# A hybrid block on eight cores: the values' second projection half moved to later slots, and convolutions in halves

## The chip, the cores and the metric

The kernel runs on one Trainium2 chip, on 8 cores at once. Each core works alone on the sequence up to its own 128 tokens, with all the weights, and the cores exchange nothing. The time of a run is that of the slowest core, in device microseconds. Each core has TensorE (PE) for matmuls, VectorE (DVE), ScalarE (ACT), GpSimd (POOL), and SyncE (SP), which here only issues DMAs. The engines run their own instruction streams in order and meet at semaphores.

## The reference, cut

One block of a network with a gated delta rule beside a sparse attention, 1024 tokens of width 1024, 8 heads of 128. The change lies in the first half, of which this is computed for each head:

```python
proj = h @ w_in[l]
qkv = causal_dwconv_silu(jnp.concatenate([qa, ka, va], axis=-1), conv_w[l])   # 4 taps
qa, ka = l2norm(qa) * GDN_DK ** -0.5, l2norm(ka)
decay = jnp.cumsum(g, axis=-1)
gamma = jnp.exp(jnp.where(causal, decay[..., :, None] - decay[..., None, :], -jnp.inf))
a_mat = jnp.where(strict, jnp.einsum('bhnid,bhnjd->bhnij', kb, k) * gamma, 0.0)
rhs = jnp.concatenate([v * beta[..., None], kb * jnp.exp(decay)[..., None]], axis=-1)
sol = lax.linalg.triangular_solve(a_mat + eye, rhs, left_side=True, lower=True)
...
_, o = lax.scan(step, S0, xs)       # the recurrence over blocks of tokens
```

The gate columns za, ga and the modulation gate are further products of the same h with weights ("fills" below).

## The kernel before

Four phases follow one another: the front (normalisation and small projections), the attention, the delta rule (`phase_delta`, from about 243 us of the span to about 655), and the merge. Only `phase_delta` changes.

Its order is written by hand in **slots**, 24 to a head. Each engine runs a loop over the slots (TensorE in steps of two) and does in each slot what is due for every head that is under way; u is the slot counted from the head's own start, and a head lives for 102 slots, so that four or five heads overlap. A slot is no clock: an engine moves on when its waits allow it. In a slot the recurrence of older heads comes first on VectorE and ScalarE; on TensorE the projection comes first, then the fills, the recurrence, and the rest, oldest head first.

The steps of head h that matter here:

- **Projection** (`project`, TensorE): key in two halves of 512 tokens (slots 0 to 3, 4 to 7), values in two (8 to 11, 12 to 15), query for 132 tokens only (20 to 23); weights and tokens are split in two 16-bit parts, three matmuls for each of 8 pieces of depth, a quarter of them (6 matmuls) a slot. Two PSUM banks take the halves in turn.
- **Eviction** (`evict`, ScalarE, L1215 and L1219): copies a half to `raw` and starts the convolution with its last tap. Slots 3, 7, 11, 15 and 23.
- **Convolution** (`convolve`, VectorE, L1326): three more taps, each one instruction over all 1024 tokens: key in slots 8, 9 and 10, values in 17, 19 and 22, query (128 tokens) in 23 to 25. Then Silu (`smooth`, ScalarE, L1224) in slots 11, 24 and 26.
- **System** in slots 12 to 15: TensorE multiplies the keys with each other (`products`, L1536); VectorE takes their lengths (`lengths`, L1338), the scales (`scales`, L1355) and the blocks of the triangular system (`system`, L1371).
- **Substitution**: SP writes the 16x16 diagonal blocks to memory (L1103) and reads them back spread over the partitions (L1109); GpSimd inverts them in 15 pairs of steps (`substitute`, L1150 and L1152), begun in slot 16.
- **The inverse is put together** from slot 31 on: `expand` (VectorE, L1396 to L1403) waits for the end of the substitution; then TensorE and VectorE alternate in slots 34 to 44 (`middle16` L1576, the x16 product L1474, `outer16` L1585, and so on). Slot 31 is slot 7 of the next head, so that `expand` of head h stands on VectorE ahead of the key convolution of head h+1.
- **Recurrence** from slot 44 on: 8 blocks in three steps, TensorE to VectorE or ScalarE and back (L1621, L1414, L1626, L1247, L1645, L1423).
- **Weights** of the next pieces: SP loads 512 KB (`load`, L1094; slots 6, 14, 22), ScalarE casts the high part (`cast`, L1263; slots 4, 12, 20), and VectorE (slots 5 and 21) or GpSimd (slot 13) takes the remainder (`rest`, L1084).
- **Fills** in heads 0 to 2: 8 matmuls of 32-bit weights from a ring, one a slot in slots 14 to 21 (L1660); in slot 22 ScalarE empties their bank (L1307) and SP loads the next two MB of the ring (`stream`, L138).

Of the kernel before, what the change touches and what calls it, by code (L numbers as in the profile page):

```python
# [23 lines left out]
P = 128  # L24
T = 1024
# [4 lines left out]
H = 8  # L30
# [945 lines left out]
def phase_delta(nc, g):  # L976
# [6 lines left out]
    with ExitStack() as ctx:  # L983
# [74 lines left out]
        STEP = {START[n] + (k if n <= BESIDE else k + k * (SPREAD - KD) // KD): (n, k) for n in range(len(FILL)) for k in range(KD)}  # L1058
        FILL_BANK = [0 if n < BESIDE else (n - BESIDE) % 2 for n in range(len(FILL))]
# [132 lines left out]
        def _(act):  # L1192
            def evict(h, j):
                nn, half = divmod(j, 2)
                m = 3 * h + nn
                if nn == 2 and half == 0:
                    return
                act.wait_ge(proj, 6 * h + j + 1)
                if half == 0 or nn == 2:
                    if m == 0:  # L1200
                        act.wait_ge(pad, 1)
                    if m >= 2:
                        act.wait_ge(conv, 3 * (m - 1))
                    if nn == 0 and h >= 4:
                        act.wait_ge(ks[h % 2], before(h - 4, 7) + 7)
                    elif nn == 1 and h >= 2:
                        act.wait_ge(vt, 2 * (h - 1))
                    elif nn == 2 and h >= 3:
                        act.wait_ge(tr[(h - 3) % 2], before(h - 3, 8) + 8)
                tap = h + 24 * (CONV_K - 1) + 8 * ORDER[nn]  # L1210
                if nn == 2:
                    nc.scalar.copy(raw[:, m % 2, PAD:PAD + QW], bank(1)[:, 0:QW]).then_inc(raw_ok, 1)
                    y, came = qy[:, h % 3], bank(1)[:, PAD:QW]
                else:
                    nc.scalar.copy(raw[:, m % 2, PAD + half * BANK:PAD + (half + 1) * BANK], bank(j % 2)).then_inc(raw_ok, 1)  # L1215
                    cols = slice(half * BANK, (half + 1) * BANK)
                    y, came = (ky[:, h % 4, cols], vy[:, h % 2, cols])[nn], bank(j % 2)

                nc.scalar.activation(y, came, ACT.Copy, scale=taps[:, tap:tap + 1]).then_inc(raw_ok, 3 if nn == 1 and half else 1)  # L1219

            def smooth(h, nn):
                y = (ky[:, h % 4], vy[:, h % 2], qy[:, h % 3])[nn]
                act.wait_ge(conv, 9 * h + 3 * nn + 3)
                nc.scalar.activation(y, y, ACT.Silu).then_inc(silu, 1)  # L1224

            def decay(h):
# [38 lines left out]
            for slot in range(END):  # L1265
# [7 lines left out]
                for h in heads(slot):  # L1273
                    u = slot - SLOTS * h
                    if u == 42:
                        act.wait_ge(xm, 3 * h + 3)
                        act.wait_ge(tx, 3 * h + 2)
                        nc.scalar.copy(x64, short(2)[64:128]).then_inc(x_ok, 1)
                    if u == 38:
                        act.wait_ge(xm, 3 * h + 2)  # L1280
                        act.wait_ge(tx, 3 * h + 1)
                        nc.scalar.copy(x32[odd(0)], edges(0, 0, odd(0)))
                        nc.scalar.copy(x32[odd(1)], edges(1, 0, odd(1))).then_inc(x_ok, 1)
                    if u == 31:
                        square_q(h)
                    if u == 12:
                        decay(h)
                    if u == 24:
                        root(h)
                    if u in (11, 24, 26):  # L1290
                        smooth(h, (11, 24, 26).index(u))
                    if u % 4 == 3 and u < SLOTS:
                        evict(h, u // 4)
                if slot % 8 == 4 and 3 <= slot // 8 + 2 < PIECES:
                    cast(slot // 8 + 2)
                if slot == NORM + 1:
                    act.wait_ge(mean, 2)
# [12 lines left out]
        def _(dve):  # L1310
# [118 lines left out]
            for slot in range(END):  # L1429
# [7 lines left out]
                for h in heads(slot):  # L1437
# [62 lines left out]
                if slot == NORM + 2:  # L1500
                    dve.wait_ge(root_ok, 1)
                    nc.vector.reciprocal(rstd[:, early], rstd[:, early]).then_inc(rstd_ok, 1)
                if slot % 8 == 5 and 3 <= slot // 8 + 2 < PIECES and not by_pool(slot // 8 + 2):
                    rest(nc.vector, dve, slot // 8 + 2)

        @block.tensor
        def _(pe):
            mm = nc.tensor.matmul

            def project(slot):  # L1510
                m, half, quarter = slot // 8, slot // 4 % 2, slot % 4
                if m >= PIECES:
                    return
                n = 2 * m + half
                if m % 3 == 2 and half == 0:
                    return
                if quarter == 0:
                    pe.wait_ge(w_ready, m + 1)
                    if n >= 2:
                        pe.wait_ge(raw_ok, 2 * (n - 1))  # L1520
                    if m % 3 == 0 and 1 <= m // 3 <= BESIDE:
                        filled(pe, m // 3 - 1)
                cols = slice(T - QW, T) if m % 3 == 2 else slice(half * BANK, (half + 1) * BANK)
                for k in (2 * quarter, 2 * quarter + 1):
                    last = three(nc.tensor, bank(half)[:, 0:cols.stop - cols.start], w_hi[:, m % 3, k], w_lo[:, m % 3, k],
                                 g.h_hi[:, k, cols], g.h_lo[:, k, cols], k == 0, k == KD - 1)
                if quarter == 3:
                    last.then_inc(proj, 2 if m % 3 == 2 else 1)

            def products(h, half):  # L1530
                pe.wait_ge(silu, 3 * h + 1)
# [115 lines left out]
            def fill(slot):  # L1647
                if slot not in STEP:
                    return
                n, k = STEP[slot]  # L1650
                if k == 0:

                    pe.wait_ge(raw_ok, 12 * n + 6 if n < BESIDE else 4 * PIECES)
                    if n >= BESIDE + 2:
                        filled(pe, n - 2)
                s = 2 * CHUNK[FILL[n]] + k // HALF_K
                if k % HALF_K == 0:
                    half_here(pe, g, s)
                rows = g.sc_col[:, k:k + 1].broadcast_to([P, P]) if FILL[n].startswith("gate") else g.h_own[:, k]
                last = mm(bank(FILL_BANK[n]), rows, g.ring[:, s % RING, k % HALF_K], start=(k == 0), stop=(k == KD - 1))  # L1660
                if k % HALF_K == HALF_K - 1:
                    last.then_inc(g.own_used, 1)

            def turn_outputs():

# [249 lines left out]
```

## Time and profile before

| | us |
|---|---|
| median of 3 runs | 693.94 (692.40 to 706.63) |
| the profiled execution | 693.62 |
| its span, core 1 (the slowest) | 691.8 |
| spans of the other cores | 680.8 to 686.7 |
| busy on core 1: TensorE | 604.2 (87%) |
| VectorE | 406.9 (59%) |
| ScalarE | 274.6 (40%) |
| GpSimd | 185.5 (27%) |

Busy times are unions of instructions on an engine. A busy TensorE isn't TensorE at its peak, since its matmuls overlap. In rows of a timeline the first number is the start in us from the span's start, the second the duration; the bracket at the end gives the engine's idle time before the instruction and what ended it. "x8" are that many alike, merged.

### The profile page before, as it was taken

The numbers are of one execution on the slowest core, as the hardware profiler recorded it, in microseconds if no ns is written. First come the engines' busy times: TensorE is split into PE (matmuls) and PEld (weight loads), VectorE is DVE, ScalarE is ACT, GpSimd is POOL, SyncE is SP. The second block draws the span as 40 slices with busy tenths as digits, with TensorE's granted clock in tenths as the row PEclk, the third lists the DMA queues.
The fourth block names the chain that finished last, engine by engine and source line by source line (L and its number), as shares of the span: only waits on it lengthen the run. The fifth ranks groups of instructions, "written<-read, shape, count | busy, mean of one in ns | idle before, by whom it ended". The sixth has DMA issues, their size and how long they took to land. (4 is left out here: it accounts for less than half of the span.)

```text
span 691.8 us, 11427 instructions; the slowest of 8 cores (680.8 to 691.8 us)
## 1 busy us (share of the span) xinstructions
PE 604.2 (87%) x4434; PEld 381.5 (55%) x4434; DVE 406.9 (59%) x868; ACT 274.6 (40%) x458; POOL 185.5 (27%) x304
## 2 busy tenths in 40 slices
PE   0698889999998899698999989899898998599775
PEld 0366338754687345355566665676656766375432
DVE  2467689997443027076476694956949569243222
ACT  4345503682442026244444445454355434223210
POOL 0101000481200024514634246342353330501000
PEclk9969999999999999979999999989999799889978
DMA  8989255349100521723525223140242300515360
GB/s 237 301 287 306 106 161 207 140 147 335 51 31 1 181 98 36 210 93 77 172 64 167 81 82 106 64 124 2 80 108 63 95 2 12 175 63 182 122 213 30
DMA packets 29734, 86.72 MB, mean 125 GB/s; under 512 B 11656, under 2 KB 13168, under 8 KB 23408
## 3 DMA queue, kind: packets, MB, share of 16 engines
q1 hardware_dynamic: 29680, 85.99, 39.3%
q8 instruction: 35, 0.57, 0.3%
q14 instruction: 19, 0.16, 0.1%
HBM read 84.88 MB, written 1.09 MB: 124 GB/s over the span
## 5 line engine op out<-in xcount | busy, mean ns | idle before, releaser
L113 PE MATMUL ps<-g_h_hi,g_w_hi 128*128 128x512 f16 (+2 forms) x368 | 131.8, 364 | 8.4 <-ACT g_late L1307 3.5
L114 PE MATMUL ps<-g_h_lo,g_w_hi 128*128 128x512 f16 (+2 forms) x368 | 131.9, 364 | 0.0
L115 PE MATMUL ps<-g_h_hi,g_w_lo 128*128 128x512 f16 (+2 forms) x368 | 131.7, 363 | 0.0
L1150 POOL TENSOR_TENSOR c_base<-g_late,c_base 128x120 f32<-128x120 f32 (+14 forms) x120 | 45.7, 381 | 101.4 <-DMA g_late<-diagonal_blocks 91.2
L1247 ACT ACTIVATE c_n_sb<-ps,c_s_neg 128x128 f32<-128x128 f32 x56 | 20.6, 367 | 101.9 <-PE ps L1626 90.1
L113 PEld LDWEIGHTS ps<-g_h_hi,g_w_hi 128*128 128x128 f16 (+1 forms) x368 | 37.6, 102 | 42.4 <-issue 11.8
L115 PEld LDWEIGHTS ps<-g_h_hi,g_w_lo 128*128 128x128 bf16 (+1 forms) x368 | 37.6, 102 | 37.6 <-issue 3.7
L114 PEld LDWEIGHTS ps<-g_h_lo,g_w_hi 128*128 128x128 f16 (+1 forms) x368 | 37.5, 102 | 31.4 <-issue 4.1
L1152 POOL TENSOR_TENSOR c_base<-c_base 128x120 f32<-128x120 f32 (+14 forms) x120 | 41.3, 344 | 9.4
L1414 DVE SCALAR_TENSOR_TENSOR c_r_sb<-ps,g_decays,c_vs 128x128 f32<-128x128 f32 x56 | 19.4, 347 | 36.8 <-PE ps L1621 36.5
L1084 POOL TENSOR_TENSOR g_w_lo<-g_w,g_w_hi 128x1024 bf16<-128x1024 f32 x7 | 14.9, 2126 | 88.7 <-ACT g_w_hi L1263 88.7
L1326 DVE SCALAR_TENSOR_TENSOR c_ky<-c_raw,g_cols,c_ky 128x1024 f32<-128x1024 f32 x24 | 30.7, 1280 | 13.2 <-ACT c_ky L1219 12.2
L1084 DVE TENSOR_TENSOR g_w_lo<-g_w,g_w_hi 128x1024 bf16<-128x1024 f32 x14 | 17.1, 1223 | 27.2 <-ACT g_w_hi L1263 27.2
L1326 DVE SCALAR_TENSOR_TENSOR c_vy<-c_raw,g_cols,c_vy 128x1024 f32<-128x1024 f32 x24 | 32.7, 1363 | 0.3
L1660 PE MATMUL ps<-g_ring,g_h_own 128*128 128x512 f32 x64 | 32.7, 631 | 0.0
L1215 ACT COPY c_raw<-ps 128x512 f32<-128x512 f32 x32 | 18.5, 577 | 30.6 <-PE ps L115 30.5
L1160 POOL TENSOR_TENSOR g_late<-g_late,g_csum 128x1024 f32<-128x1024 f32 x8 | 15.3, 1912 | 56.7 <-DMA g_late<-cumulative_sums 56.7
L1626 PE MATMUL ps<-c_r_sb,c_t 128*128 128x128 f32 x112 | 23.8, 295 | 6.6 <-DVE c_r_sb L1414 6.6
L1423 DVE SCALAR_TENSOR_TENSOR c_state<-c_state,g_decays,ps 128x128 f32<-128x128 f32 x48 | 16.5, 344 | 21.3 <-PE ps L1645 21.0
L156 PE MATMUL ps<-g_ring,g_h_own 128*128 128x512 f32 x64 | 27.8, 592 | 0.0
L1263 ACT CAST g_w_hi<-g_w 128x1024 f16<-128x1024 f32 x21 | 21.8, 1036 | 14.1 <-DMA g_w<-in_w_kv 14.0
L1626 PEld LDWEIGHTS ps<-c_r_sb,c_t 128*128 128x128 f32 x112 | 18.9, 194 | 14.9 <-DVE c_r_sb L1414 10.5
(301 smaller groups left out, 1316.6 us busy)
## 6 DMA issues: line engine op xcount, KB each, us to landing
g_ring<-in_w_own SPq DMA_DIRECT2D x38, 1024.0 KB, 7.0
g_w<-in_w_kv SPq DMA_DIRECT2D x24, 512.0 KB, 9.5
a_ada<-in_w_mod SPq DMA_DIRECT2D x8, 1024.0 KB, 7.8
g_late<-diagonal_blocks SPq DMA_DIRECT2D x32, 256.0 KB
a_xt<-in_xt_dram SPq DMA_DIRECT2D x8, 512.0 KB, 11.0
g_late<-cumulative_sums SPq DMA_DIRECT2D x8, 512.0 KB, 4.1
g_w<-in_w_latent SPq DMA_DIRECT2D x1, 1024.0 KB, 13.9
b_uk<-in_uk_dram SPq DMA_DIRECT2D x1, 1024.0 KB, 9.5
```

What stands on the lines that cost most here:

```text
L113: pe.matmul(out, a_hi, b_hi, start=first, stop=False)
L114: pe.matmul(out, a_hi, b_lo, start=False, stop=False)
L115: return pe.matmul(out, a_lo, b_hi, start=False, stop=last)
L156: last = nc.tensor.matmul(out, rows(half * HALF_K + k), g.ring[:, s % RING, k], start=(half == 0 and k == 0), stop=(half == 1 and k == HAL ...
L1084: ops.tensor_tensor(w_lo[:, m % 3], w32[:, m % 2], w_hi[:, m % 3], ALU.subtract).then_inc(w_ready, 1)
L1150: nc.gpsimd.tensor_tensor(part, table[:, j, :, j + 1:BASE], tc[:, :, j:j + 1].broadcast_to([P, NT, left]), ALU.mult).then_inc(sub, 1)
L1152: nc.gpsimd.tensor_tensor(tc[:, :, j + 1:BASE], tc[:, :, j + 1:BASE], part, ALU.subtract).then_inc(sub, 1)
L1247: nc.scalar.activation(n_sb[:, c], at(6 + c, 1), ACT.Copy, scale=(s_neg if i else s_pos)[:, i, h:h + 1]).then_inc(n_ok[c], 1)
L1263: nc.scalar.copy(w_hi[:, m % 3], w32[:, m % 2]).then_inc(w_cast, 1)
L1326: nc.vector.scalar_tensor_tensor(out=y, in0=came, scalar=taps[:, tap:tap + 1], in1=y, op0=ALU.mult, op1=ALU.add).then_inc(conv, 1)
L1626: last = mm(at(6 + c, 1), t2[:, h % 3, i], r_sb[:, c], start=True, stop=True)
L1660: last = mm(bank(FILL_BANK[n]), rows, g.ring[:, s % RING, k % HALF_K], start=(k == 0), stop=(k == KD - 1))
```

## The change

The order of work in the slots, and the size of the convolutions:

- the values' second projection half goes from slots 12 to 15 to one quarter each in slots 14, 16, 18 and 20; the query's goes from slots 20 to 23 to 22 and 23, two quarters each; its evictions come in slots 21 and 23;
- a head's five projection groups take the two PSUM banks strictly in turn (`bank_of`), and waits on evictions are counted through `evicted`;
- key and values are convolved in halves of 512 tokens, each when its half is there: keys in slots 4 to 6 and 8 to 10, values in 22 to 24 and 24 to 26, query in 27 and 28; Silu of values and query in slots 27 and 29;
- the fills of heads 0 to 2 take slots 14 to 19, their bank is emptied and the ring loaded in slot 20;
- the cast of slot 20 goes to 22, the remainder on VectorE of slot 21 to slot 2 of the next head.

```diff
+        PROJECT = {4 * j + q: [(j, q)] for j in range(3) for q in range(4)}
+        PROJECT.update({14 + 2 * q: [(3, q)] for q in range(4)})
+        PROJECT.update({22 + half: [(5, 2 * half), (5, 2 * half + 1)] for half in range(2)})
+        EVICT = {3: 0, 7: 1, 11: 2, 21: 3, 23: 5}
+        def bank_of(h, j):
+            return (5 * h + min(j, 4)) % 2
+        def evicted(h, j):
+            return 12 * h + (2, 4, 6, 10, 10, 12)[j]
+        def convolved(m):
+            return 15 * (m // 3) + (6, 12, 15)[m % 3] if m >= 0 else 0
...
-        OUT = [START[n] + (8 if n < BESIDE else SPREAD + 2) for n in range(len(FILL))]
+        OUT = [START[n] + (6 if n < BESIDE else SPREAD + 2) for n in range(len(FILL))]
+        BESIDES = {0: [0], 1: [1], 2: [2, 3], 3: [4], 4: [5, 6], 5: [7]}
...
-                    if u in (11, 24, 26):
-                        smooth(h, (11, 24, 26).index(u))
-                    if u % 4 == 3 and u < SLOTS:
-                        evict(h, u // 4)
-                if slot % 8 == 4 and 3 <= slot // 8 + 2 < PIECES:
+                    if u in (11, 27, 29):
+                        smooth(h, (11, 27, 29).index(u))
+                    if u in EVICT:
+                        evict(h, EVICT[u])
+                if slot % SLOTS in (4, 12, 22) and 3 <= slot // 8 + 2 < PIECES:
                     cast(slot // 8 + 2)
...
-            def convolve(h, nn, j):
+            def convolve(h, nn, half, j):
-                dve.wait_ge(raw_ok, 2 * (6 * h + 2 * nn + 2))
+                dve.wait_ge(raw_ok, evicted(h, 5 if nn == 2 else 2 * nn + half))
                 if j:
-                    dve.wait_ge(conv, 3 * m + j)
+                    dve.wait_ge(conv, convolved(m - 1) + 3 * half + j)
+                cols = slice(half * BANK, (half + 1) * BANK)
-                    y, came = (ky[:, h % 4], vy[:, h % 2])[nn], raw[:, m % 2, PAD - 3 + j:PAD - 3 + j + T]
+                    y, came = (ky[:, h % 4, cols], vy[:, h % 2, cols])[nn], raw[:, m % 2, PAD - 3 + j + half * BANK:PAD - 3 + j + (half + 1) * BANK]
                 nc.vector.scalar_tensor_tensor(out=y, in0=came, scalar=taps[:, tap:tap + 1], in1=y, op0=ALU.mult, op1=ALU.add).then_inc(conv, 1)
...
+                    if u in (4, 5, 6):
+                        convolve(h, 0, 0, u - 4)
                     if u in (8, 9, 10):
-                        convolve(h, 0, u - 8)
-                    if u in (17, 19, 22):
-                        convolve(h, 1, (17, 19, 22).index(u))
-                    if u in (23, 24, 25):
-                        convolve(h, 2, u - 23)
+                        convolve(h, 0, 1, u - 8)
+                    if u in (22, 23, 24):
+                        convolve(h, 1, 0, u - 22)
+                    if u in (24, 25, 26):
+                        convolve(h, 1, 1, u - 24)
+                    if u in (27, 28):
+                        convolve(h, 2, 0, u - 27)
+                    if u == 28:
+                        convolve(h, 2, 0, 2)
...
-                if slot % 8 == 5 and 3 <= slot // 8 + 2 < PIECES and not by_pool(slot // 8 + 2):
-                    rest(nc.vector, dve, slot // 8 + 2)
+                if slot % SLOTS in (2, 5) and 3 <= (slot - 3) // 8 + 2 < PIECES:
+                    rest(nc.vector, dve, (slot - 3) // 8 + 2)
...
             def project(slot):
...
+                for j, quarter in PROJECT.get(slot % SLOTS, []):
+                    nn, half = divmod(j, 2)
+                    m = 3 * h + nn
+                    if quarter == 0:
+                        pe.wait_ge(w_ready, m + 1)
+                        if j >= 2:
+                            pe.wait_ge(raw_ok, evicted(h, j - 2 if j < 5 else 2))
+                        elif h:
+                            pe.wait_ge(raw_ok, evicted(h - 1, (3, 5)[j]))
+                        if j == 5 and h < BESIDE:
+                            filled(pe, h)
```

## Rows read from the trace of the kernel before

**Rows 1.** Spans and mean granted clocks of the cores: the slowest core.

```profile
core 1: 691.8 us, clock 0.940
```

**Rows 2.** Stretch of head 5's projection, core 1: us, busy by engine, clock, DMA.

```profile
457.07:498.85 41.78, 38.86 (x365) 25.93 (x363) 31.11 (x75) 20.05 (x37) 18.14 (x34) 1.00 0.25 73
```

**Rows 3.** Waits by engine and line: us in total, times, longest.

```profile
DVE g_late L1396 <- POOLq L1155: 21.7, 6, 6.6
```

**Rows 4.** Timeline, TensorE: key products of heads 1, 5, 7; recurrence in head 5.

```profile
305.94 2.05 PE L1536 MATMUL ps<-c_ky 128*128 128x128 f32 x16
...
480.59 1.12 PE L1585 MATMUL ps<-c_t,c_x 64*64 64x32 f32 x32 [0.32 <-DVE c_x L1474]
481.64 2.05 PE L1536 MATMUL ps<-c_ky 128*128 128x128 f32 x16
486.12 0.38 PE L1621 MATMUL ps<-c_state,c_ky 128*128 128x128 f32 x2
...
504.47 0.38 PE L1645 MATMUL ps<-c_n_sb,c_kd 128*128 128x128 f32 x2
...
507.50 0.38 PE L1621 MATMUL ps<-c_state,c_ky 128*128 128x128 f32 x2
...
569.62 2.05 PE L1536 MATMUL ps<-c_ky 128*128 128x128 f32 x16
```

**Rows 5.** Timeline, VectorE, from one `expand` to the next.

```profile
472.91 0.51 DVE L1396 STREAM_TRANSPOSE g_late<-c_base 128x128 f32<-128x128 f32 x2 [3.38 <-POOLq L1155]
...
479.68 0.85 DVE L1474 TENSOR_TENSOR c_x<-ps,g_const 64x256 f32<-64x256 f32 x2
...
485.59 2.12 DVE L1355 TENSOR_SCALAR c_sse<-c_ssk 128x8 f32<-128x8 f32 x1
...
488.67 2.16 DVE L1371 SCALAR_TENSOR_TENSOR c_a_t<-ps,c_s_pos,c_gam 128x128 f32<-128x128 f32 x8
...
510.78 1.23 DVE L1084 TENSOR_TENSOR g_w_lo<-g_w,g_w_hi 128x1024 bf16<-128x1024 f32 x1 [2.50 <-ACT g_w_hi L1263]
...
515.47 0.51 DVE L1396 STREAM_TRANSPOSE g_late<-c_base 128x128 f32<-128x128 f32 x2 [3.21 <-POOLq L1155]
```

**Rows 6.** Timeline, GpSimd, same turn: remainder of weights, two steps of head 5's substitution.

```profile
485.56 2.12 POOL L1084 TENSOR_TENSOR g_w_lo<-g_w,g_w_hi 128x1024 bf16<-128x1024 f32 x1 [12.75 <-ACT g_w_hi L1263]
...
502.54 0.54 POOL L1150 TENSOR_TENSOR c_base<-g_late,c_base 128x120 f32<-128x120 f32 x1 [9.26 <-DMA g_late<-diagonal_blocks]
...
510.90 1.24 POOL L1152 TENSOR_TENSOR c_base<-c_base 128x48 f32<-128x48 f32 x1
```

**Rows 7.** Timeline, GpSimd: first and last of the 30 steps in head 7.

```profile
590.83 0.41 POOL L1150 TENSOR_TENSOR c_base<-g_late,c_base 128x120 f32<-128x120 f32 x1 [27.48 <-DMA g_late<-diagonal_blocks]
...
602.36 0.21 POOL L1152 TENSOR_TENSOR c_base<-c_base 128x8 f32<-128x8 f32 x1
```

**Rows 8.** Timelines, GpSimd and VectorE, at the start of head 1's substitution.

```profile
325.27 2.82 POOL L1150 TENSOR_TENSOR c_base<-g_late,c_base 128x120 f32<-128x120 f32 x1 [9.80 <-DMA g_late<-diagonal_blocks]
...
325.43 1.21 DVE L1084 TENSOR_TENSOR g_w_lo<-g_w,g_w_hi 128x1024 bf16<-128x1024 f32 x1
326.56 1.27 DVE L1326 SCALAR_TENSOR_TENSOR c_vy<-c_raw,g_cols,c_vy 128x1024 f32<-128x1024 f32 x1
```

**Rows 9.** Instructions of two lines: ns min/median/max, first and last start, form.

```profile
L1326 DVE SCALAR_TENSOR_TENSOR c_ky<-c_raw,g_cols,c_ky x24: 1270/1279/1286, 256.1 to 566.5; 128x1024 f32<-128x1024 f32 x24
...
L1326 DVE SCALAR_TENSOR_TENSOR c_qy<-c_raw,g_cols,c_qy x24: 335/352/582, 277.3 to 588.2; 128x128 f32<-128x128 f32 x24
...
L1825 DVE SCALAR_TENSOR_TENSOR d_out<-g_late,d_ss x2: 744/747/750, 687.0 to 687.7; 128x512 f32<-128x512 f32 x2
```

**Rows 10.** Timelines, SP and ScalarE: head 1's query weights and the ring loads.

```profile
279.27 1.06 SPq L1094 DMA_DIRECT2D g_w<-in_w_kv  x1
280.38 3.65 SPq L138 DMA_DIRECT2D g_ring<-in_w_own  x2
...
294.03 1.04 ACT L1263 CAST g_w_hi<-g_w 128x1024 f16<-128x1024 f32 x1 [12.08 <-DMA g_w<-in_w_kv]
```

More of the change, by code:

```diff
@@ L1056, in phase_delta @@
         START = [SLOTS * n + 14 if n < BESIDE else SLOTS * H + 2 + SPREAD * (n - BESIDE) for n in range(len(FILL))]
-        OUT = [START[n] + (8 if n < BESIDE else SPREAD + 2) for n in range(len(FILL))]
-        STEP = {START[n] + (k if n <= BESIDE else k + k * (SPREAD - KD) // KD): (n, k) for n in range(len(FILL)) for k in range(KD)}
-        FILL_BANK = [0 if n < BESIDE else (n - BESIDE) % 2 for n in range(len(FILL))]
+        OUT = [START[n] + (6 if n < BESIDE else SPREAD + 2) for n in range(len(FILL))]
+        BESIDES = {0: [0], 1: [1], 2: [2, 3], 3: [4], 4: [5, 6], 5: [7]}
+        STEP = {START[n] + d: (n, ks) for n in range(BESIDE) for d, ks in BESIDES.items()}
+        STEP.update({START[n] + (k if n <= BESIDE else k + k * (SPREAD - KD) // KD): (n, [k]) for n in range(BESIDE, len(FILL)) for k in range(KD)})
+        FILL_BANK = [bank_of(n, 2) if n < BESIDE else (n - BESIDE) % 2 for n in range(len(FILL))]
         FILL_TO = {"za": (g.za, ACT.Silu), "ga": (g.ga, ACT.Sigmoid), "gate": (g.gate, ACT.Copy)}
@@ L1202, in evict @@
                     if m >= 2:
-                        act.wait_ge(conv, 3 * (m - 1))
+                        act.wait_ge(conv, convolved(m - 2))
                     if nn == 0 and h >= 4:
@@ L1211, in evict @@
                 if nn == 2:
-                    nc.scalar.copy(raw[:, m % 2, PAD:PAD + QW], bank(1)[:, 0:QW]).then_inc(raw_ok, 1)
-                    y, came = qy[:, h % 3], bank(1)[:, PAD:QW]
+                    nc.scalar.copy(raw[:, m % 2, PAD:PAD + QW], bank(bank_of(h, j))[:, 0:QW]).then_inc(raw_ok, 1)
+                    y, came = qy[:, h % 3], bank(bank_of(h, j))[:, PAD:QW]
                 else:
-                    nc.scalar.copy(raw[:, m % 2, PAD + half * BANK:PAD + (half + 1) * BANK], bank(j % 2)).then_inc(raw_ok, 1)
+                    nc.scalar.copy(raw[:, m % 2, PAD + half * BANK:PAD + (half + 1) * BANK], bank(bank_of(h, j))).then_inc(raw_ok, 1)
                     cols = slice(half * BANK, (half + 1) * BANK)
-                    y, came = (ky[:, h % 4, cols], vy[:, h % 2, cols])[nn], bank(j % 2)
+                    y, came = (ky[:, h % 4, cols], vy[:, h % 2, cols])[nn], bank(bank_of(h, j))
                 nc.scalar.activation(y, came, ACT.Copy, scale=taps[:, tap:tap + 1]).then_inc(raw_ok, 3 if nn == 1 and half else 1)
@@ L1222, in smooth @@
                 y = (ky[:, h % 4], vy[:, h % 2], qy[:, h % 3])[nn]
-                act.wait_ge(conv, 9 * h + 3 * nn + 3)
+                act.wait_ge(conv, convolved(3 * h + nn))
                 nc.scalar.activation(y, y, ACT.Silu).then_inc(silu, 1)
@@ L1510, in project @@
             def project(slot):
-                m, half, quarter = slot // 8, slot // 4 % 2, slot % 4
-                if m >= PIECES:
+                h = slot // SLOTS
+                if h >= H:
                     return
[L1514 to L1528, printed above, removed]
+                for j, quarter in PROJECT.get(slot % SLOTS, []):
[9 more added lines that the diff above has]
+                            filled(pe, h)
+                    cols = slice(T - QW, T) if nn == 2 else slice(half * BANK, (half + 1) * BANK)
+                    for k in (2 * quarter, 2 * quarter + 1):
+                        last = three(nc.tensor, bank(bank_of(h, j))[:, 0:cols.stop - cols.start], w_hi[:, nn, k], w_lo[:, nn, k],
+                                     g.h_hi[:, k, cols], g.h_lo[:, k, cols], k == 0, k == KD - 1)
+                    if quarter == 3:
+                        last.then_inc(proj, 2 if nn == 2 else 1)
             def products(h, half):
@@ L1649, in fill @@
                     return
-                n, k = STEP[slot]
-                if k == 0:
-                    pe.wait_ge(raw_ok, 12 * n + 6 if n < BESIDE else 4 * PIECES)
+                n, ks = STEP[slot]
+                if ks[0] == 0:
+                    pe.wait_ge(raw_ok, evicted(n, 2) if n < BESIDE else 4 * PIECES)
                     if n >= BESIDE + 2:
                         filled(pe, n - 2)
[L1656 to L1662, printed above, removed]
+                for k in ks:
+                    s = 2 * CHUNK[FILL[n]] + k // HALF_K
+                    if k % HALF_K == 0:
+                        half_here(pe, g, s)
+                    rows = g.sc_col[:, k:k + 1].broadcast_to([P, P]) if FILL[n].startswith("gate") else g.h_own[:, k]
+                    last = mm(bank(FILL_BANK[n]), rows, g.ring[:, s % RING, k % HALF_K], start=(k == 0), stop=(k == KD - 1))
+                    if k % HALF_K == HALF_K - 1:
+                        last.then_inc(g.own_used, 1)
             def turn_outputs():
```

## The prediction

> **What bounds the kernel now.** I read the spans and clocks of the cores first: the metric is the slowest core, here core 1, and all sums are made on it [rows 1]. Its profiled execution took 693.62 us for a span of 691.8 us, so 1.8 us lie around the span; the median of the runs shown is 693.94 us, 0.3 us above. Next, the busy times of the 42 us that head 5's projection takes: TensorE is busy for 38.86 us at full clock, VectorE for 31.11 us [rows 2]. So TensorE could save 2.9 us a head at most. But the view of the waits has a line that such a stage should not have: VectorE waits 21.7 us in all, six times, for the end of GpSimd's substitution [rows 3]. That is the sign of a ring of work through the engines, and the timeline of one turn of it shows the whole ring:
>
> - VectorE's `expand` of head 4 starts at 472.91 after 3.38 us of waiting for GpSimd; then come the three key convolutions of head 5, and the x16 product ends at 480.53 [rows 5]: 7.62 us.
> - TensorE's `outer16` starts at 480.59 after 0.32 us idle, released by that x16 product, and the key products of head 5 at 481.64 [rows 4]: 1.11 us.
> - lengths, `scales`, `system`: the last ends at 488.67 + 2.16 = 490.83 [rows 5]: 9.19 us.
> - diagonal blocks out to memory and back; GpSimd's first step at 502.54 [rows 6]: 11.71 us.
> - 30 substitution steps on GpSimd, then the next `expand` at 515.47 [rows 5, 6]: 12.93 us.
>
> The sum is 42.56 us, and it is closed: the next turn begins where it ends. Neither engine is full; the order of the program makes head h+1's key convolution stand behind head h's `expand`. From the key products of head 1 (305.94) to those of head 7 (569.62) six turns take 263.7 us, 43.9 us each [rows 4].
>
> **What the change does, part by part.** The ring's time decides, so each part is costed by what it does to the ring.
>
> *Projection spread (slots 12 to 15 to slots 14 to 20, query to 22 and 23).* TensorE issues the same matmuls. In slot 12 it no longer has 12 of them ahead of `outer16`, but in a steady turn that cover isn't on the ring: TensorE already waits there for VectorE [rows 4]. So the part is worth nothing to the ring, and it puts the 12 matmuls of slots 12 and 13 behind the key products. Twelve such fill the time between the products' end (481.64 + 2.05) and the recurrence at 486.12, about 2.5 us [rows 4]. With part of a stall won back, I put the next head's first projection 19.0 us after the key products instead of 17.2 us (498.85 - 481.64, the end of the stretch in [rows 2] and [rows 4]). The banks alternate, and each is still waited for two groups back; the fill's bank has to be free at slot 22 instead of the next head's slot 0, and ScalarE empties it in slot 20: nothing on the ring. The cast of slot 20 goes to 22, behind the eviction that frees its buffer; TensorE needs it ten slots later.
>
> *Convolutions in halves.* A row of 512 elements from two operands in SBUF took 0.747 us, one of 1024 took 1.279 us, one of 128 took 0.352 us [rows 9]. Twelve halves in place of six wholes cost VectorE 12 x 0.747 - 6 x 1.279 = 1.3 us a head, hidden as VectorE has 11 us free [rows 2]. Between `expand` and x16 only the second key half stays: three times 0.53 us less, 7.62 becomes 6.0 us. A gain of 1.6 us a turn.
>
> *What now stands in front of `expand`.* An instruction of 512 elements is a "half" below: two for each of three taps. Slots 22 to 30 of VectorE get the values' six halves (before: three wholes in 17, 19, 22), the weight remainder (`rest`, moved from slot 21 to slot 2 of the next head), the query's three, the three of the first key half and the `rest` of slot 5. That is the time in which GpSimd substitutes. What do VectorE's two-operand instructions cost GpSimd? Head 7's substitution, with none of them inside, runs from 590.83 to 602.57: 11.74 us [rows 7]. In head 5 it takes 12.83 us, 1.09 more: one `rest` of 1.23 us starts at 510.78, and the GpSimd step at 510.90 takes 1.24 us [rows 5, 6]. With the 0.13 us of the query (below) taken off, that `rest` cost 0.96 us. In head 1 a `rest` at 325.43 and a value convolution at 326.56 stand back to back, and the GpSimd step at 325.27 lasts 2.82 us against 0.41 in head 7: 2.41 us lost, all of their time [rows 7, 8]. The three query convolutions cost 0.13 us between them: 0.54 against 0.41 [rows 6, 7]. So a lone instruction of VectorE costs its duration less some 0.3 us, and a follower costs all of it. The 512-element half lies between the rows of 128 and 1024; its ends are 0 and 0.75 us, and I take 0.45 us.
>
> Which of them fall inside? With the system ending 9.2 us after the key products and the read-back at +11.7, GpSimd starts at +20.9. VectorE's slots follow TensorE's pairs of slots, which took 3.03 us each (504.47 to 507.50) [rows 4], from +19.0: the values' first two halves are done by +21, the other four come from +22.6 to +26.4, a `rest` at once after, the three key halves and the other `rest` from +29 to +33.5. All these are inside. Seven halves at 0.45 are 3.2 us, two `rest` at 0.96 are 1.9 us, three places where one follows another directly give 0.3 us each, 0.9 us, and the query's 0.1: 6.1 us. GpSimd takes 11.75 + 6.1 = 17.85 us instead of 12.83. VectorE is through with slot 30 at about +34, GpSimd at +38.7: GpSimd stays last, and the wait at `expand` gets longer.
>
> The new turn: 6.0 + 1.1 + 9.2 + 11.7 + 17.85 + 0.1 = 46.0 us. Six of them are 276.0 us against 263.7: +12.3 us. I take 46.0 for the two turns with fills also, as the moved fill keeps its eight matmuls.
>
> The Trainium skill ("SBUF — State Buffer", "Who interferes with whom") says that a VectorE instruction with two SBUF inputs and a GpSimd instruction that reads SBUF exclude each other, the first holding the port for the whole instruction. The row of 2.82 us agrees; the query's 0.13 us for 1.1 us of work doesn't at first sight. By its letter each half costs its 0.75 us, and it speaks against this change.
>
> *Start and end.* In head 0 nothing covers the ring yet: without the 12 matmuls (2.5 us) in front the key products wait for the key's Silu only, and `scales` no longer meets GpSimd's `rest` (about 2 us, as in head 5 [rows 5, 6]): an estimate of 4.5 us sooner for the system and the diagonal. Head 1 is held up by the query weights: their load is issued at 279.27 and the cast waits 12.08 us, until 294.03 [rows 10]. The change puts the two ring loads (slot 20, 1 MB each) ahead of it on SP's queue, 3.65 us of issuing [rows 10], which the sooner diagonal pays for. As `outer16` of head 0 also loses 12 matmuls ahead of it, I take head 1's key products 6 us sooner (0 if the load lands 3 us later than before, 9 if it gains all). The weight load of slot 6 moves later, as it waits for the moved `rest` (to about +27.7), but its cast is due only at about +48: 20 us later, and even the crowded landing in head 1 took 14.8 us from its issue [rows 10]: hidden. ScalarE's Silu of the values (slot 27) and of the query (29) waits for convolutions that end at about +26.4 and +29.5; behind them are the next key's eviction, a cast and TensorE's turn of the query (+31), so nothing is late, but only 1 us is left. The last head gets value halves into its substitution: +1.5 us (0 to 3).
>
> Sum on core 1: +12.3 - 6 + 1.5 = +7.8 us, so 701.4 us; since the turns shown include clock lows of core 1 that a longer wait swallows, I say 700 us.
>
> **Rivals.**
> 1. *The halves are short enough to hide between GpSimd's steps*, as the query's did. Then only the second `rest` is added: GpSimd 11.75 + 1.9 + 0.1 = 13.75, the turn 41.9 us, near TensorE's 38.86 us busy plus stalls. Six turns are 251 us: -12.7 - 6 = 675 us. For it: the 128-element rows. Against: they are shorter than the lost 0.3 us, the halves more than twice that.
> 2. *The lock takes whole durations.* Seven halves at 0.75 and two `rest` at 1.22 are 7.7 us, the turn is 47.6 us, six are 285.6: +21.9 - 6 + 2 = 711.5 us. It decides once a substitution loses over 7.1 us. For it: the step of 2.82 us. Against: the 0.3 us that the lone instruction gave back. This is how the Trainium skill's rule above, taken to the letter, would have it.
> 3. *The scales slip past GpSimd's remainder.* `scales` took 2.12 us at 485.59, as GpSimd's `rest` had begun 0.03 us before [rows 5, 6]. Both follow the key convolution through chains that the change leaves alone, so I expect the tie again. If VectorE gets ahead, 1.9 us a turn go: 264.6 us for six, 690 us.
> 4. *TensorE is the bound and the spread is simply its gain*: 2.9 us idle a head, six heads, -17 - 6: 671 us. Against it: `expand` waits for GpSimd, with TensorE ahead. It shares rival 1's condition and its chance.
>
> **How the numbers follow.** The forecast has 0.59 (692 to 707 us), rivals 1 and 4 together 0.14 (668 to 684), rival 2 0.17 (707 to 720), rival 3 0.10 (686 to 694). The range 684 to 712 leaves out most of the first pair and the upper part of rival 2. A difference of 2% (14 us) is about what a measurement of this kernel can tell from no change: faster by more 0.13, within 0.70, slower by more 0.17.
>
> **What would show it.** GpSimd's substitution at 17 to 18 us in heads 2 to 6, with long steps beside VectorE's halves; `expand` waiting over 4 us for it; `expand` to x16 in 6.0 us; the key products 46 us apart; `scales` still 2.1 us; the cast in head 1 by about 290 us. The prediction is wrong if the substitution stays at 13 us, or if TensorE waits for a Silu at the query's turn or for a convolution before it waits for `expand`.

## The result: 1.8% slower, and the profile after

The changed kernel took 706.87 us, the median of four executions (706.15 to 708.75). Against the kernel before on the same chip the ratio is 1.0181, with an interval of 1.0134 to 1.0228. (Executions in which one half of the chip ran disturbed are left out of this ratio and of all below; of before, 692.40 and 693.94 us remain here.) The forecast was 700 us in a range of 684 to 712: the time lies in the range, 6.9 us above the forecast.

The profiled execution took 706.34 us. The view of the cores, us and mean granted TensorE clock, answers to [rows 1]; the slowest core is now core 0:

```profile
core 0: 704.6 us, clock 0.921
core 1: 692.9 us, clock 0.932
...
core 7: 703.2 us, clock 0.926
```

From slowest core to slowest core the span grew by 12.8 us. Head 1's key products start at 306.31 (before 305.94): +0.4. (Head 0's first projection, where the changed phase begins, stands 2.0 us later, at 244.66 against 242.65; counted from there they come 1.6 us sooner on these two cores, and 0.1 us later on the mean of all cores.) The six turns to those of head 7 take 276.7 us (263.7): +13.0. What follows takes 121.6 us (122.2): -0.6. So the time was lost in the six turns of the ring that the prediction describes. Groups of the page, busy us and mean ns of one, the two of GpSimd first as they were before (core 1), then after:

```profile
L1150 POOL TENSOR_TENSOR c_base<-g_late,c_base 128x120 f32<-128x120 f32 (+14 forms) x120 | 45.7, 381 | 101.4 <-DMA g_late<-diagonal_blocks 91.2
L1152 POOL TENSOR_TENSOR c_base<-c_base 128x120 f32<-128x120 f32 (+14 forms) x120 | 41.3, 344 | 9.4
```

```profile
L1169 POOL TENSOR_TENSOR c_base<-g_late,c_base 128x120 f32<-128x120 f32 (+14 forms) x120 | 50.6, 422 | 100.5 <-DMA g_late<-diagonal_blocks 90.2
...
L1171 POOL TENSOR_TENSOR c_base<-c_base 128x120 f32<-128x120 f32 (+14 forms) x120 | 56.6, 472 | 9.4
...
L1346 DVE SCALAR_TENSOR_TENSOR c_ky<-c_raw,g_cols,c_ky 128x512 f32<-128x512 f32 x48 | 38.4, 799 | 11.8 <-ACT c_ky L1238 9.6
L1346 DVE SCALAR_TENSOR_TENSOR c_vy<-c_raw,g_cols,c_vy 128x512 f32<-128x512 f32 x48 | 39.1, 825 | 6.5 <-ACT c_vy L1238 4.6
```

GpSimd's substitution steps (lines 1169 and 1171, before 1150 and 1152) do the same work as before, yet they are now busy for 107.2 us (before 87.0). VectorE's timeline on core 0, from one `expand` to the next, answers to [rows 5]:

```profile
485.22 0.51 DVE L1416 STREAM_TRANSPOSE g_late<-c_base 128x128 f32<-128x128 f32 x2 [4.60 <-POOLq L1174]
...
490.65 0.86 DVE L1494 TENSOR_TENSOR c_x<-ps,g_const 64x256 f32<-64x256 f32 x2 [0.18 <-PE ps L1604]
...
498.32 0.17 DVE L1375 TENSOR_SCALAR c_sse<-c_ssk 128x8 f32<-128x8 f32 x1
...
499.81 2.15 DVE L1391 SCALAR_TENSOR_TENSOR c_a_t<-ps,c_s_pos,c_gam 128x128 f32<-128x128 f32 x8
...
515.30 2.60 DVE L1346 SCALAR_TENSOR_TENSOR c_vy<-c_raw,g_cols,c_vy 128x512 f32<-128x512 f32 x3
...
518.43 0.74 DVE L1346 SCALAR_TENSOR_TENSOR c_vy<-c_raw,g_cols,c_vy 128x512 f32<-128x512 f32 x1
519.09 1.41 DVE L1103 TENSOR_TENSOR g_w_lo<-g_w,g_w_hi 128x1024 bf16<-128x1024 f32 x1
...
522.07 1.70 DVE L1346 SCALAR_TENSOR_TENSOR c_ky<-c_raw,g_cols,c_ky 128x512 f32<-128x512 f32 x2
523.69 1.33 DVE L1103 TENSOR_TENSOR g_w_lo<-g_w,g_w_hi 128x1024 bf16<-128x1024 f32 x1
...
530.54 0.50 DVE L1416 STREAM_TRANSPOSE g_late<-c_base 128x128 f32<-128x128 f32 x2 [4.60 <-POOLq L1174]
```

GpSimd's timeline of the same turn answers to [rows 6]:

```profile
496.26 2.13 POOL L1103 TENSOR_TENSOR g_w_lo<-g_w,g_w_hi 128x1024 bf16<-128x1024 f32 x1 [11.15 <-ACT g_w_hi L1282]
...
514.32 0.40 POOL L1169 TENSOR_TENSOR c_base<-g_late,c_base 128x120 f32<-128x120 f32 x1 [9.75 <-DMA g_late<-diagonal_blocks]
...
515.29 0.39 POOL L1169 TENSOR_TENSOR c_base<-g_late,c_base 128x112 f32<-128x112 f32 x1
515.76 0.73 POOL L1171 TENSOR_TENSOR c_base<-c_base 128x112 f32<-128x112 f32 x1
516.57 0.70 POOL L1169 TENSOR_TENSOR c_base<-g_late,c_base 128x104 f32<-128x104 f32 x1
517.35 0.79 POOL L1171 TENSOR_TENSOR c_base<-c_base 128x104 f32<-128x104 f32 x1
...
519.56 1.14 POOL L1169 TENSOR_TENSOR c_base<-g_late,c_base 128x88 f32<-128x88 f32 x1
...
524.02 1.18 POOL L1171 TENSOR_TENSOR c_base<-c_base 128x64 f32<-128x64 f32 x1
...
530.22 0.21 POOL L1171 TENSOR_TENSOR c_base<-c_base 128x8 f32<-128x8 f32 x1
```

The substitution runs from 514.32 to 530.43, 16.1 us (before 12.83). Four value halves, three key halves and two remainders fall inside it. The three value halves from 515.30 stand back to back, and three GpSimd steps beside them take 0.70 to 0.79 instead of some 0.39: one half costs one step about 0.35. The halves stretch as well: the three take 2.60 us, where three of 0.747 [rows 9] make 2.24. Each `rest` costs one step about 0.8 (1.14 and 1.18 against 0.35 and 0.32). And `expand` waits 4.60 us for GpSimd (before 3.2 to 3.4 [rows 5]).

TensorE's timeline of the turn's start (answers to [rows 4]):

```profile
487.64 0.69 PE L1654 MATMUL ps<-c_r_sb,c_t 128*128 128x128 f32 x2 [2.79 <-DVE c_r_sb L1434]
...
491.69 1.92 PE L1613 MATMUL ps<-c_t,c_x 64*64 64x32 f32 x32
493.54 3.78 PE L1564 MATMUL ps<-c_ky 128*128 128x128 f32 x16
```

and the stretches around it (columns as in [rows 2]; the clock is the number behind the last engine):

```profile
457.00:487.00 30.00, 26.44 (x185) 16.82 (x183) 18.60 (x34) 13.00 (x26) 14.03 (x32) 1.00 0.27 73
...
491.00:498.00 7.00, 7.00 (x55) 6.10 (x55) 4.13 (x22) 5.16 (x7) 1.74 (x1) 0.50 0.25 57
```

TensorE waits 2.79 us because `expand` is late. After that its granted clock is 0.50, the lower of its two levels (1.2 GHz), and `outer16` takes 1.92 us instead of 1.12, the key products 3.78 instead of 2.05. They start 2.0 us after x16, not 1.1. On all cores, the key products take over 2.3 us in 42 of the 56 heads 1 to 7; before, in none.

### The profile page after: what moved, and what is told of

Read it like the earlier page. It is cut to its first block and busy times, and to the rows that moved or that the text cites. A ratio compares the mean times of both kernels' runs of the same rounds, so it can differ in the third digit from the quotient of the medians.

```text
span 704.6 us, 11507 instructions; the slowest of 8 cores (692.9 to 704.6 us)
## 1 busy us (share of the span) xinstructions
PE 611.0 (87%) x4434; PEld 392.0 (56%) x4434; DVE 418.4 (59%) x916; ACT 274.2 (39%) x458; POOL 202.7 (29%) x304
## 5 line engine op out<-in xcount | busy, mean ns | idle before, releaser
L113 PE MATMUL ps<-g_h_hi,g_w_hi 128*128 128x512 f16 (+2 forms) x368 | 130.3, 361 | 4.9 <-PEq L1885 2.8
L114 PE MATMUL ps<-g_h_lo,g_w_hi 128*128 128x512 f16 (+2 forms) x368 | 129.8, 360 | 0.0
L115 PE MATMUL ps<-g_h_hi,g_w_lo 128*128 128x512 f16 (+2 forms) x368 | 128.6, 357 | 0.0
L1169 POOL TENSOR_TENSOR c_base<-g_late,c_base 128x120 f32<-128x120 f32 (+14 forms) x120 | 50.6, 422 | 100.5 <-DMA g_late<-diagonal_blocks 90.2
L1171 POOL TENSOR_TENSOR c_base<-c_base 128x120 f32<-128x120 f32 (+14 forms) x120 | 56.6, 472 | 9.4
L1346 DVE SCALAR_TENSOR_TENSOR c_ky<-c_raw,g_cols,c_ky 128x512 f32<-128x512 f32 x48 | 38.4, 799 | 11.8 <-ACT c_ky L1238 9.6
L1346 DVE SCALAR_TENSOR_TENSOR c_vy<-c_raw,g_cols,c_vy 128x512 f32<-128x512 f32 x48 | 39.1, 825 | 6.5 <-ACT c_vy L1238 4.6
L1689 PE MATMUL ps<-g_ring,g_h_own 128*128 128x512 f32 x64 | 32.4, 625 | 0.0
L1649 PE MATMUL ps<-c_state,c_ky 128*128 128x128 f32 x112 | 23.0, 289 | 7.3 <-DVE c_state L1443 7.3
L1649 PEld LDWEIGHTS ps<-c_state,c_ky 128*128 128x128 f32 x112 | 19.5, 197 | 15.2 <-DVE c_state L1443 10.1
```

Of the source, the lines that this page charges most:

```text
L113: pe.matmul(out, a_hi, b_hi, start=first, stop=False)
L114: pe.matmul(out, a_hi, b_lo, start=False, stop=False)
L115: return pe.matmul(out, a_lo, b_hi, start=False, stop=last)
L1169: nc.gpsimd.tensor_tensor(part, table[:, j, :, j + 1:BASE], tc[:, :, j:j + 1].broadcast_to([P, NT, left]), ALU.mult).then_inc(sub, 1)
L1171: nc.gpsimd.tensor_tensor(tc[:, :, j + 1:BASE], tc[:, :, j + 1:BASE], part, ALU.subtract).then_inc(sub, 1)
L1649: mm(at(6 + c, 0), ky[:, h % 4, tok], state[:, c], start=True, stop=True).then_inc(ks[c], 1)
```

## The experiments

Each kernel's ring was taken apart from its timelines as in the prediction. The table gives means over the eight cores and heads 3 to 6, in us ("start" is from head 0's first projection to head 1's key products, "idle" TensorE's in a turn; a turn is the five columns before it and 0.1 to 0.2 us between the substitution and `expand`):

| kernel | expand to x16 | x16 to key products | key products to system's end | memory | substitution | turn | six turns | start | idle |
|---|---|---|---|---|---|---|---|---|---|
| before | 7.64 | 1.27 | 8.94 | 11.87 | 12.96 | 42.87 | 261.7 | 60.8 | 3.17 |
| after | 6.18 | 1.84 | 8.60 | 12.06 | 16.29 | 45.08 | 273.3 | 60.9 | 4.13 |
| values early | 6.03 | 1.66 | 8.91 | 11.89 | 15.03 | 43.64 | 266.4 | 60.9 | 3.30 |
| two operands | 7.62 | 2.93 | 8.24 | 11.60 | 15.21 | 45.71 | 277.1 | 62.1 | 4.50 |
| one operand | 7.62 | 1.21 | 9.00 | 12.00 | 13.34 | 43.31 | 263.4 | 60.6 | 2.91 |
| remainder late | 7.62 | 1.24 | 7.58 | 12.01 | 13.18 | 41.74 | 257.2 | 58.8 | 2.56 |
| load first | 6.18 | 1.86 | 8.61 | 11.97 | 16.31 | 45.04 | 272.6 | 56.0 | 4.12 |
| keys alone | 6.06 | 3.05 | 7.58 | 11.99 | 14.48 | 43.27 | 263.5 | 58.1 | 3.54 |
| all out | 6.05 | 1.21 | 7.37 | 12.05 | 15.49 | 42.28 | 258.1 | 57.1 | 2.71 |

**Values early.** The changed kernel, but the values' halves are convolved where the kernel before had its wholes:

```diff
-                    if u in (22, 23, 24):
-                        convolve(h, 1, 0, u - 22)
-                    if u in (24, 25, 26):
-                        convolve(h, 1, 1, u - 24)
+                    if u in (16, 17, 19):
+                        convolve(h, 1, 0, (16, 17, 19).index(u))
+                    if u in (21, 22):
+                        convolve(h, 1, 1, u - 21)
+                    if u == 22:
+                        convolve(h, 1, 1, 2)
```

> The changed kernel, with only the values' convolutions moved out of the time in which GpSimd substitutes: first half in slots 16, 17 and 19, second half in 21 and 22. Theory of the lock (VectorE's instructions with two SBUF operands stop GpSimd's substitution, and the ring through it sets the turn): substitution 16.3 us becomes 14.5 to 15 us in heads 3 to 6, as four halves at 0.38 us leave it; the turn shortens by as much, six turns by 9 to 11 us, the run ends near 696 us (changed kernel 706.9). Rival that the spread projection or the later Silu made the new wait: no change, 707 us.

700.88 us, ratio to before 1.0109 (1.0040 to 1.0177). The substitution falls by 1.26 us, the turn by 1.44, the six turns by 6.9 where 9 to 11 were expected: some 0.35 us for each half that leaves the substitution (3.6 a turn on the mean). Where the values stand is 6.9 of the 11.6 us that the six turns lost; by the ratios, whose intervals overlap, it is 0.7 of the 1.8%.

**Two operands, one operand.** The kernel before, with six more VectorE instructions of 512 elements in slots 3, 4 and 6 of each head, whose result nothing uses: once with two operands in SBUF, once transposes with one operand that take as long.

```diff
+                    if u in (3, 4, 6):
+                        for n in range(2):
...
+                            nc.vector.scalar_tensor_tensor(out=spare, in0=g.const[:, 0:BANK], scalar=taps[:, 0:1], in1=g.const[:, BASE:BASE + BANK], op0=ALU.mult, op1=ALU.add).then_inc(spared, 1)
```

> The kernel before, with six more instructions of VectorE a head in slots 3, 4 and 6, each over 128x512 elements with two SBUF operands, results never used, the form of a half convolution. Theory of the lock: each costs GpSimd's substitution 0.33 to 0.45 us, 2.0 to 2.7 us a head, and every turn is longer by that: 12 to 16 us over six turns, about 708 us. Rival that only VectorE's own time counts: VectorE waits 2.2 to 3.6 us a turn for GpSimd ahead of expand, 6 x 0.75 = 4.5 us fill that and delay expand by 1 to 2 us a turn, the substitution stays at 12.8 us. Rival that such short ones hide between GpSimd's steps: 694 us.

> The same, with six transposes over 128x512 elements in the same places: one SBUF operand, about as long. Theory of the lock: substitution as in the kernel before (12.7 to 14 us), the turn longer by nothing or by what VectorE itself comes late at expand (under 1 us), about 694 to 698 us. Rival that VectorE's time counts: as the run with two operands.

GpSimd's and VectorE's timelines with two operands (core 2), two of the six:

```profile
519.88 0.78 POOL L1151 TENSOR_TENSOR c_base<-g_late,c_base 128x96 f32<-128x96 f32 x1
520.74 0.74 POOL L1153 TENSOR_TENSOR c_base<-c_base 128x96 f32<-128x96 f32 x1
...
519.70 1.53 DVE L1495 SCALAR_TENSOR_TENSOR g_late<-g_const,g_cols 128x512 f32<-128x512 f32 x2
```

and with one operand (core 1):

```profile
511.56 0.39 POOL L1153 TENSOR_TENSOR c_base<-c_base 128x96 f32<-128x96 f32 x1
512.09 0.35 POOL L1151 TENSOR_TENSOR c_base<-g_late,c_base 128x88 f32<-128x88 f32 x1
512.52 0.36 POOL L1153 TENSOR_TENSOR c_base<-c_base 128x88 f32<-128x88 f32 x1
...
511.76 1.45 DVE L1495 STREAM_TRANSPOSE g_late<-g_const 128x512 f32<-128x512 f32 x2
```

VectorE is as busy in both, but only the two-operand kind stretches GpSimd's steps: substitution +2.25 us, 0.375 for each, against +0.38, 0.06 for each. (The two kinds differ in operation as well as in operands.) The times of one execution each, 711.39 and 696.03 us, stand apart in the same way. So it is not VectorE's time that the halves cost, but GpSimd's. The Trainium skill ("SBUF — State Buffer", "Who interferes with whom") says that a VectorE instruction with at most one SBUF input, outside the two-port modes, doesn't contend with GpSimd; these rows agree. That the loser waits out the whole instruction is not how the price comes out: 0.375 us for one of 0.75. Nor does one operand alone keep an instruction clear of GpSimd: `scales` has one, and took 2.12 us beside GpSimd's `rest` [rows 5, 6] (0.17 where the `rest` waits, below).

In the two-operand kernel TensorE waits for `expand` too, and its clock falls there as well. But its 12 projection matmuls still stand ahead of `outer16`. Its TensorE timeline, the end of the x16 product on VectorE and two stretches, core 2:

```profile
488.05 0.80 PE L1632 MATMUL ps<-c_r_sb,c_t 128*128 128x128 f32 x2 [3.40 <-DVE c_r_sb L1415]
...
491.05 0.61 PE L113 MATMUL ps<-g_h_hi,g_w_hi 128*128 128x512 f16 x1
...
494.79 0.38 PE L113 MATMUL ps<-g_h_hi,g_w_hi 128*128 128x512 f16 x1
...
495.98 1.12 PE L1591 MATMUL ps<-c_t,c_x 64*64 64x32 f32 x32
...
492.40 0.85 DVE L1475 TENSOR_TENSOR c_x<-ps,g_const 64x256 f32<-64x256 f32 x2
```

```profile
491.00:493.00 2.00, 2.00 (x9) 0.74 (x6) 1.99 (x5) 0.49 (x1) 0.00 (x0) 0.50 0.00 0
...
497.00:499.10 2.10, 2.10 (x21) 1.98 (x18) 1.86 (x5) 2.09 (x3) 0.00 (x0) 1.00 0.03 8
```

The projection takes the slow clock (0.61 to 0.64 us a matmul for most of the 12, 0.38 from 494.79 on), and when `outer16` comes, the clock is 1.00. But the ring pays for it here too: the x16 product ends at 493.25, and `outer16` starts 2.7 us later, behind the slow projection. On the mean x16 to the key products takes 2.93 us in this kernel, against 1.27 before and 1.84 in the changed one, so that the turn grows by 2.84 us, more than the substitution. In the kernels of the table the key products ran slow in 24 to 42 of 56 heads where the projection is spread, and in none where it isn't.

**Remainder late.** The kernel before; GpSimd's `rest` waits until the head's `scales` are through (rival 3 by force):

```diff
                 if slot % 8 == 5 and 3 <= slot // 8 + 2 < PIECES and by_pool(slot // 8 + 2):
+                    pool.wait_ge(s_ok, 4 * (slot // SLOTS) + 4)
                     rest(nc.gpsimd, pool, slot // 8 + 2)
```

> The kernel before, with GpSimd's remainder of the weights made to wait for the four small scale instructions of VectorE, so that these go first. Theory of the ring: scales take 0.17 us instead of 2.12 in heads 3 to 6, each turn is 1.9 us shorter where it was 2.12 us, 8 to 10 us in all, about 685 us, unless TensorE's 38.9 us a head become the bound before that. Rival that the ring isn't what sets the turn: no change, 694 us.

VectorE's and GpSimd's timelines, core 7:

```profile
441.18 0.17 DVE L1356 TENSOR_SCALAR c_sse<-c_ssk 128x8 f32<-128x8 f32 x1
...
441.95 2.13 POOL L1084 TENSOR_TENSOR g_w_lo<-g_w,g_w_hi 128x1024 bf16<-128x1024 f32 x1 [13.55 <-DVE c_s_neg L1361]
```

686.18 us, ratio 0.9899 (0.9861 to 0.9937). `scales` take 0.17 us in every head, the system ends 1.36 us sooner, the turn is 1.13 shorter. The tie between `scales` and `rest` was on the ring, and one wait takes it off.

**Load first.** The changed kernel, but SP issues the query weights ahead of the two ring loads:

```diff
-                if slot in OUT:
+                late = [t + 2 if n < BESIDE else t for n, t in enumerate(OUT)]
+                if slot in late:
...
-                    s = 2 * CHUNK[FILL[OUT.index(slot)]] + RING
+                    s = 2 * CHUNK[FILL[late.index(slot)]] + RING
```

> The changed kernel, with the ring loads of heads 0 to 2 put back behind the weight load of slot 22 on SP's queue (ScalarE's part of slot 20 stays). If the ring loads ahead of it are what keeps head 1's query weights late, their cast comes 3 to 5 us sooner after the start of head 0's projection (48.8 us after it in the changed kernel, mean of the cores), and head 1's key products with it: 57 to 58 us after that start instead of 60.9. Rival that the memory traffic as a whole sets the landing: no change, 48 to 49 us and 60 to 61 us. The turns stay at 45 us in both.

ScalarE's timeline, first of the changed kernel (core 0), then with the load first (core 6), the cast of the query weights in head 1:

```profile
293.78 1.04 ACT L1282 CAST g_w_hi<-g_w 128x1024 f16<-128x1024 f32 x1 [9.99 <-DMA g_w<-in_w_kv]
```

```profile
288.97 1.04 ACT L1283 CAST g_w_hi<-g_w 128x1024 f16<-128x1024 f32 x1 [5.41 <-DMA g_w<-in_w_kv]
```

Counted from head 0's start, on the mean of the cores, the cast comes at 43.1 us instead of 48.8 (before 48.0), and head 1's key products 4.9 us sooner; the ring is as in the changed kernel. The one execution that counts took 699.98 us.

**Remainder out.** Values early, and the `rest` of slot 2 moved to slot 23.

```diff
-                if slot % SLOTS in (2, 5) and 3 <= (slot - 3) // 8 + 2 < PIECES:
+                if slot % SLOTS in (23, 5) and 3 <= (slot - 3) // 8 + 2 < PIECES:
```

> The changed kernel with the values' convolutions early as in the run with values early, and VectorE's weight remainder of slot 2 moved ahead to slot 23 of the head before. Theory of the lock: one remainder less beside the substitution, 0.8 us a head off 15.0 us: 14.2 us in heads 3 to 6; turns of 42.8 us instead of 43.6, about 690 to 697 us. Rival that a remainder costs no more than a half: 14.65 us.

No time of it can be compared; the substitution took 14.74 us on the mean, 0.3 less than with the values early, where 0.8 were to go. Slot 23 isn't far enough away: in the kernel "all out" below, which has the same edit, that `rest` still meets a substitution step. Its timelines of VectorE and GpSimd, core 2:

```profile
497.68 1.41 DVE L1103 TENSOR_TENSOR g_w_lo<-g_w,g_w_hi 128x1024 bf16<-128x1024 f32 x1
...
498.09 1.22 POOL L1170 TENSOR_TENSOR c_base<-g_late,c_base 128x96 f32<-128x96 f32 x1
```

**Keys alone.** The kernel before with the remainder late and only the key's convolution in halves (slots 4 to 6 and 8 to 10); the projection isn't spread.

```diff
+                    if u in (4, 5, 6):
+                        convolve(h, 0, u - 4)
                     if u in (8, 9, 10):
-                        convolve(h, 0, u - 8)
+                        convolve(h, 0, u - 8, 1)
```

> The kernel before with two edits: GpSimd's remainder after the scales, as in the run with it late, and the key's convolution alone in halves (slots 4 to 6 and 8 to 10). The values' projection isn't spread. Ring theory: 1.6 us off expand to x16, three halves at 0.38 us on the substitution, 0.45 us less a turn than with the remainder late alone: turns of 41.3 us, six of them 254.5 us (257.2 there), about 683 us. If the spread projection were worth something by itself, this one comes out clearly behind the run with all moved out; by the ring theory both agree within 3 us.

TensorE's timeline, core 4 (the x16 product ends at 474.57 there):

```profile
471.64 1.12 PE L1586 MATMUL ps<-g_late,c_a_t 64*64 64x32 f32 x32
472.70 0.39 PE L113 MATMUL ps<-g_h_hi,g_w_hi 128*128 128x512 f16 x1
...
475.08 0.38 PE L115 MATMUL ps<-g_h_hi,g_w_lo 128*128 128x512 f16 x1
...
475.83 1.12 PE L1595 MATMUL ps<-c_t,c_x 64*64 64x32 f32 x32
476.88 2.05 PE L1546 MATMUL ps<-c_ky 128*128 128x128 f32 x16
```

The 12 matmuls that the spread takes away run from 472.70, so `outer16` starts 1.26 us after x16, and the key products 2.31 us after it instead of 1.1 (on the mean of the cores 3.05, with the remainder late alone 1.24). With the substitution 1.3 us longer for its three halves, the turn is 43.27 us against 41.74 there: what the halves save before x16, 1.56 us, is lost twice over. 690.29 and 699.19 us in two executions, from which no ratio comes.

**All out.** The changed kernel with values early, the `rest` at slot 23, GpSimd's remainder late and the load first.

> The changed kernel with all of these: values' convolutions early, the remainder of slot 2 in slot 23, GpSimd's remainder after the scales, loads before the ring loads. Ring theory: expand to x16 6.0, products 1.1, system 7.6, way through memory 12.0, substitution 14.2, hand-over 0.1: a turn of 41.0 us in heads 3 to 6, six turns of about 252 us (before 261.7, mean of the cores), the run 682 to 685 us. If TensorE is the bound by then, turns stay at 42 us or more with TensorE waiting for nothing: 687 us.

684.78 us in the one execution that counts; the turn took 42.28 us, not the 41.0 expected. The substitution is what missed, 15.49 us instead of 14.2: it starts sooner in this kernel, so that both remainders and, on the mean, 1.6 value halves a turn still fall inside it. TensorE still idles 2.71 us a turn, so it is not the bound there either. Run again beside the kernel before it took 687.93 us (median), ratio 0.9898 (0.9831 to 0.9965); one repeat more of it (684.32 us), and one of the remainder late, gave no ratio.

> The changed kernel with all four moves, for an interval: about 685 us, ratio 0.985 to 0.995 to the kernel before, as the turns and the start of the first profile have it (3.6 us over six turns and 3.8 us at the start). If the spread and the early start bring nothing, the ratio is 1.

Both this version and the remainder late alone are about 1% faster than before, and so, by the quotient of the ratios, some 2.8% faster than the change. The change's parts, better placed, end where one wait in the old kernel ends: a sooner start (57.1 against 58.8 us) pays for a longer turn (42.28 against 41.74).

## Why the prediction held, and where it did not

- **The ring and its sign.** `expand` waits for GpSimd longer (4.87 us on the mean, before 2.48), and the substitution grows more than the key convolution shrinks. In the table the turn changes by +3.33 substitution, -1.46 before x16, +0.57 from x16 to the key products (1.27 to 1.84), -0.34 system, +0.19 memory: +2.29 against +2.21 measured. The six turns were forecast at 276.0 us and took 276.7 on the slowest core. That they agree so closely is luck. The prices inside that sum were wrong both ways, and on core 0 the way through memory took 12.6 us on the mean, not 11.7. The base was wrong as well: the forecast adds its changes to head 5's turn of 42.56 us, but compares six such turns with the six before, which average 43.9. By its parts it makes a turn 3.4 us longer, by its totals 2.1; the table has 2.2.
- **The substitution was put at 17.85 us; it took 16.3.** A half costs 0.35 (values early) to 0.43 us (keys alone), not 0.45; a `rest` 0.8, not 0.96. The term for followers, 3 x 0.3, was wrong in kind: between back-to-back instructions GpSimd gets a step in. [rows 8], from which it was taken, shows a step that did wait for two; why it was passed over there stays open.
- **x16 to the key products was kept at 1.1 us; on core 0 it took 2.0.** Two steps failed here. One is the end of the sum, where 1.4 us were taken off because a longer wait would swallow clock lows: the longer wait is followed by a low, and it falls on `outer16` and the products. The other is "the part is worth nothing to the ring", of the spread. It is worth something. It takes 12 matmuls out of the way of the sooner x16: with halves but no spread x16 to the key products takes 3.05 us (keys alone), in the changed kernel 1.84. It also lets the slow clock fall on `outer16` and the products, whose lengths then end 4.50 us after the products' start, 3.91 before. Leaving the projection there is no cure for the slow clock: the projection then runs slow itself, and `outer16` waits behind it (two operands: 2.93 us). Where `expand` waits less, as with all out (2.22 us), x16 to the products is 1.21 us on the mean.
- **`scales` at 2.1 us: they took 0.17 to 0.51 in five of core 0's heads 1 to 6.** Rival 3 came in part, by a way that the prediction didn't have: VectorE isn't ahead, the lengths are late (they end 4.3 to 4.7 us after the products' start there, not 3.9), and by then GpSimd's `rest` is all but over. It paid back 0.34 us a turn, not 1.9. The remainder late shows the whole price, 1.36 us.
- **The start was put at -6 us; it was +0.4, and +0.1 on the mean of the cores counted from head 0's first projection.** The diagonal is sooner as forecast (head 0's system ends 23.4 us after the head's start, before 27.6), but the cast didn't come by 290 us: the ring loads ahead on SP's queue, for which "the sooner diagonal pays", cost all that it gained. The range given for this term ended at 0, and there it fell. With the load first, the key products come 4.9 us sooner.
- **The end, +1.5 us:** head 7's substitution grew from 11.74 to 13.55 us; the read-back on this core was 2.9 us shorter than on core 1 before, so that -0.6 is left.
- **The sum:** it was 701.4 us and the profiled execution took 706.3: 6.4 us from the start (2.0 of them from ahead of the changed phase), 0.7 from the turns, -2.1 from the end. The start is the term that missed.
- **Rivals 1, 2 and 4.** The halves don't hide (two operands: 0.375 each). The substitution loses 4.6 us against head 7's 11.74 [rows 7], short of the 7.1 from which rival 2 decides. TensorE isn't the bound: its idle time grew from 3.17 to 4.13 us a turn.

## What to carry to other kernels

Before work is moved beside another engine's, look at what that engine does there: VectorE had time enough, but each 512-element instruction with two operands in SBUF took about 0.38 us from GpSimd, which was last on the ring. A short instruction with a long duration (`scales`, 2.12 us against 0.17) marks such a tie on the path, and one wait that undid it was worth as much as the whole change at its best. A load that is moved past another on a queue has to be priced by when the other lands, not by its issuing.

## What was not expected of the hardware

A stall's price includes the work after it: 2.79 us of waiting were followed by a clock of 0.50 from 491 to 498 us, and what comes first then pays. With the projection there, the key products took 2.05 us; without it, up to 3.78. That does not make the projection a free cover: with it in front, the products started 2.93 us after x16, without it 1.84. And of two VectorE instructions of nearly the same length, the one with two operands in SBUF cost GpSimd 0.375 us, the transpose with one 0.06.
